# Low parts of the weights of 35 slabs moved from GpSimd to VectorE, and the decays of the second mixer spread by a one-pass product of three parts

### What is the reference?

```python
def first_block(x, meta_tokens, norm1_w, w_in, ..., w_out, norm2_w, ffn_w_up, ...):
    h = jnp.concatenate([meta, x], axis=1)                    # 272 tokens
    u = rmsnorm(h, norm1_w[l])
    proj = u @ w_in[l]
    hg_q, hg_f, hg_i, hg_g, m2_z, m2_xbc, m2_dt = jnp.split(proj, PROJ_SPLITS, axis=-1)
    out_a = hgrn2_mixer(hg_q, hg_f, hg_i, hg_g, lbs[l], hg_norm_w[l])
    out_b = mamba2_mixer(m2_z, m2_xbc, m2_dt, ...)
    h = h + jnp.concatenate([out_a, out_b], axis=-1) @ w_out[l]
    h = h + conv_glu_ffn(rmsnorm(h, norm2_w[l]), ...)
    ...

def mamba2_mixer(z, xbc, dt_pre, ...):
    xbc = silu(causal_dwconv(xbc, conv_w, conv_b))            # 4 taps
    dt = softplus(dt_pre + dt_bias)
    a_cum = cumsum(dt * -exp(a_log), per chunk)
    seg = a_cum[:, :, :, None] - a_cum[:, :, None, :]
    l_mat = exp(where(causal, seg, -inf))
    y_diag = einsum('bnijgh,bnjghp->bnighp', cb[..., None] * l_mat, x * dt)
    ...
```

### Which lines change?

The low parts of slabs 0 to 34 become a VectorE operation; those of slabs 35 to 136 stay with GpSimd. They get a stage of their own ("low"), which for slabs 1 to 34 is put one step of the list behind the rounding of the half. The accumulated decays [16, 272] are taken apart once into three parts of the one-pass type, which lie at rows 0, 32 and 64 of one tile (other rows zero); a second tile holds three copies of the identity in the same rows. The spread of a head is then one product over 80 rows in the one-pass type in place of one over 16 rows in full float32.

```diff
+def low_engine(n, half):
+    return "vector" if n < 35 else "pool"
 ...
             put("split", n, half)
+            if low_engine(n, half) == "pool":
+                put("low", n, half)
+            elif n == 0:
+                put("low", n, half)
+            else:
+                later(("low", n, half), 1)
 ...
+        ac_mid = place("m2_ac_mid", [M2H, T1], R, cur)
+        ac_parts, pick = place("m2_ac_parts", [80, T1], R, cur), place("m2_pick", [80, M2H], R, cur)
 ...
 # TensorE, m_spread
-                    mm(banks[4][:, 0:T1], con_("ident", M2H, M2H)[:, h:h + 1].to_broadcast([M2H, P]), DT[1][:], True, True
+                    mm(banks[4][:, 0:T1], pick[:, h:h + 1].to_broadcast([80, P]), ac_parts[:], True, True
                        ).then_inc(S["m_spread"])
 ...
 # ScalarE, once
+                    fn(ac_parts[0:M2H, :], DT[1][:], ACT.Copy).then_inc(S["dt_a"])
+                    for r in (0, 32, 64):
+                        fn(pick[r:r + M2H, :], con[r:r + M2H, CON["ident"] + r:CON["ident"] + r + M2H], ACT.Copy
+                           ).then_inc(S["dt_a"])
+                    fn(ac_mid[:], DT[2][:], ACT.Copy).then_inc(S["dt_a"])
+                    fn(ac_parts[32:32 + M2H, :], ac_mid[:].bitcast(F), ACT.Copy).then_inc(S["dt_a"])
 # VectorE, once
+                tt(s_[:], e[:], ac_parts[0:M2H, :].bitcast(F), SUB).then_inc(S["dt_v"])
+                tt(ac_parts[64:64 + M2H, :], s_[:], ac_mid[:].bitcast(F), SUB).then_inc(S["dt_v"])
 ...
 # VectorE
-                if kind == "split" and a[0] <= 1:
+                if kind == "low" and low_engine(*a) == "vector":
                     n, half = a
                     c = half_of(slabs[n], half)
-                    v.wait_ge(*at("high", *stage))
-                    tt(w_low[n][:, c], raw[n][:, c], w_high[n][:, c].bitcast(F), SUB).then_inc(S["low_first"])
+                    v.wait_ge(*at("high", "split", n, half))
+                    tt(w_low[n % NSPLIT][:, c], raw[n % NRAW][:, c], w_high[n % NSPLIT][:, c].bitcast(F), SUB
+                       ).then_inc(S["low_vector"])
```

More of the change, by code:

```diff
@@ L436, in m2_dt @@
         put("dt", 6)
+        yield
+        put("dt", 7)
+        yield
+        put("dt", 8)
     def m2_scores():
@@ L648, in of @@
         if kind == "split":
-            return {"high": 1, ("low" if at[0] >= 2 else "low_first"): 1}
+            return {"high": 1}
+        if kind == "low":
+            return {"low_" + low_engine(*at): 1}
         if kind == "mm":
@@ L670, in of @@
         if kind == "dt":
-            return {"dt_v": (1, 3, 1, 9, 5, 0, 4)[at[0]], "dt_a": (2, 0, 0, 0, 1, 0, 0)[at[0]], "dt_p": int(at[0] == 5)}
+            return {"dt_v": (1, 3, 1, 9, 5, 0, 4, 1, 1)[at[0]], "dt_a": (2, 0, 0, 0, 1, 0, 0, 5, 1)[at[0]],
+                    "dt_p": int(at[0] == 5)}
         if kind == "a_turn":
@@ L884, in evicted, with lowered @@
             return at("evict", "read", *tile_of[kind, arg])
+        def lowered(n, half):
+            return at("low_" + low_engine(n, half), "low", n, half)
         def tile_done(n, i):
@@ L1039, in sync_program @@
                         sp.wait_ge(*at("high", "split", old, 1))
-                        sp.wait_ge(*at("low" if old >= 2 else "low_first", "split", old, 1))
+                        for half in range(2):
+                            sp.wait_ge(*lowered(old, half))
                     for c0, w, src, p0, p1 in s.pieces:
@@ L1082, in tensor_program @@
                     mm(o, hi[:, k, c0:c0 + m], x2, False, False)
-                    pe.wait_ge(*at("low" if n >= 2 else "low_first", "split", n, half))
+                    pe.wait_ge(*lowered(n, half))
                     ins = mm(o, lo[:, k, c0:c0 + m], x1, False, end)
@@ L1196, in tensor_program @@
                         pe.wait_ge(*at("head_v", "head_out", HEADS - 1, 3))
-                    mm(banks[4][:, 0:T1], con_("ident", M2H, M2H)[:, h:h + 1].to_broadcast([M2H, P]), DT[1][:], True, True
+                    pe.wait_ge(*at("dt_a", "dt", 8))
+                    pe.wait_ge(*at("dt_v", "dt", 8))
+                    mm(banks[4][:, 0:T1], pick[:, h:h + 1].to_broadcast([80, P]), ac_parts[:], True, True
                        ).then_inc(S["m_spread"])
@@ L1490, in scalar_program @@
                     fn(heads16[:, 2:3], heads16[:, 1:2], ACT.Exp).then_inc(S["dt_a"])
+                elif kind == "dt" and a[0] == 7:
+                    act.wait_ge(*at("dt_v", "dt", 4))
+                    act.wait_ge(S["zeros"], 9)
+                    act.wait_ge(L["con"], 16)
+                    fn(ac_parts[0:M2H, :], DT[1][:], ACT.Copy).then_inc(S["dt_a"])
+                    for r in (0, 32, 64):
+                        fn(pick[r:r + M2H, :], con[r:r + M2H, CON["ident"] + r:CON["ident"] + r + M2H], ACT.Copy
+                           ).then_inc(S["dt_a"])
+                    act.wait_ge(*at("dt_v", *stage))
+                    fn(ac_mid[:], DT[2][:], ACT.Copy).then_inc(S["dt_a"])
+                elif kind == "dt" and a[0] == 8:
+                    act.wait_ge(*at("dt_a", "dt", 7))
+                    fn(ac_parts[32:32 + M2H, :], ac_mid[:].bitcast(F), ACT.Copy).then_inc(S["dt_a"])
                 elif kind == "m_xcopy":
@@ L1913, in dt_step @@
                     ts(nacT[0:rows, c0:c0 + w], banks[STAT][0:rows, 48 + c0:48 + c0 + w], -1.0, MUL).then_inc(S["dt_v"])
+            elif step == 7:
+                v.wait_ge(*at("dt_a", "dt", 7, back=4))
+                tt(s_[:], e[:], ac_parts[0:M2H, :].bitcast(F), SUB).then_inc(S["dt_v"])
+            elif step == 8:
+                v.wait_ge(*at("dt_a", "dt", 7))
+                v.wait_ge(S["zeros"], 9)
+                tt(ac_parts[64:64 + M2H, :], s_[:], ac_mid[:].bitcast(F), SUB).then_inc(S["dt_v"])
         def read(v, stage, tt, ts, stt):
@@ L2027, in gpsimd_program @@
             pool = Engine(engine)
-            started = False
             for stage in order:
@@ L2036, in gpsimd_program @@
                     engine.tensor_tensor(square_to("n1", k), H[:, k, :], H[:, k, :], MUL).then_inc(S["square_g"])
[L2037 to L2044, removed]
+                elif kind == "split" and a == (2, 0):
+                    for t in (kinv[:], kend[:], v_[:], score[0][:], score[1][:], mpad[:, 0, 0:3], mpad[:, 1, 0:3],
+                                  ac_parts[:].bitcast(F), pick[:].bitcast(F)):
+                        engine.memset(t, 0.0).then_inc(S["zeros"])
+                elif kind == "low" and low_engine(*a) == "pool":
+                    n, half = a
+                    c = half_of(slabs[n], half)
+                    pool.wait_ge(*at("high", "split", n, half))
                     engine.tensor_tensor(w_low[n % NSPLIT][:, c], raw[n % NRAW][:, c], w_high[n % NSPLIT][:, c].bitcast(F), SUB
-                                         ).then_inc(S["low"])
+                                         ).then_inc(S["low_pool"])
                 elif kind == "square" and a[0] == "g":
```

### What did one profiled run look like?

The page is one execution under the profiler, slowest core; times in us unless marked ns, Lnnn a source line. Parts: engine busy times, 40 slices in busy tenths (PEclk is TensorE's granted clock), DMA queues, the critical chain, the costliest instruction groups (busy, mean ns, idle before and its releaser), DMA issues.

```text
span 1033.8 us, 18077 instructions
## 1 busy us (share of the span) xinstructions
PE 956.2 (92%) x7302; PEld 902.1 (87%) x7302; DVE 586.8 (57%) x1237; ACT 541.2 (52%) x920; POOL 655.6 (63%) x314
## 2 busy tenths in 40 slices
PE   4789999996989799999999978989999999999996
PEld 3789999985778589999999967878889999999996
DVE  5856667657877555666652158764434656666211
ACT  5346555554454457666655554344544676566432
POOL 6454354534445367888878764755656978888881
PEclk9889999988989989999999979999999999999998
DMA  9332323232232226555545934534425656555531
GB/s 287 118 123 83 122 83 123 82 111 74 68 116 82 81 97 214 188 198 170 187 160 178 209 83 122 156 90 122 124 82 174 213 168 202 183 192 166 184 113 41
DMA packets 169426, 143.88 MB, mean 139 GB/s; under 512 B 15232, under 2 KB 167040, under 8 KB 169344
## 3 DMA queue, kind: packets, MB, share of 16 engines
q1 hardware_dynamic: 167840, 140.41, 44.1%
q10 hardware_dynamic: 1504, 2.33, 0.7%
HBM read 141.68 MB, written 1.05 MB: 138 GB/s over the span
## 4 chain that ended last, share of the span: by engine, by line
PE 72%; DVE 16%; ACT 7%; issue 4%; DMA 0%; POOL 0%; ACTq 0%; DVEq 0%; SPq 0%
PE bank L1054 70%; DVE m_cv L1568 2%; ACT w_high L1307 2%; ACT L1307 1%; DVE sco L1568 1%; DVE H L1568 1%; DVE hg_qdec L1562 1%; DVE relu L1565 1%; DVE m_SEG L1565 1%; DVE hg_q L1568 1%; DVE XL L1568 1%; DVE m_Y L1568 1%; DVE hg_state L1568 0%; DVE m_pad L1562 0%; DVE m_MT L1568 0%
## 5 line engine op out<-in xcount | busy, mean ns | idle before, releaser
L2045 POOL TENSOR_TENSOR w_low<-w_raw,w_high 128x1024 fp32r<-128x1024 f32 (+3 forms) x270 | 631.1, 2361 | 302.8 <-ACT w_high L1307 302.6
L1054 PE MATMUL bank<-XH,w_high 128*128 128x256 f32 (+3 forms) x1480 | 444.2, 300 | 15.1 <-ACT XH L1307 9.3
L1054 PE MATMUL bank<-XH,w_low 128*128 128x256 f32 (+3 forms) x1480 | 426.8, 288 | 3.0 <-DVE w_low L1562 3.0
L1054 PE MATMUL bank<-XL,w_high 128*128 128x256 f32 (+3 forms) x1480 | 426.8, 288 | 1.0 <-DVE XL L1568 0.9
L1307 ACT ACTIVATE w_high<-w_raw 128x1024 fp32r<-128x1024 f32 (+4 forms) x274 | 266.5, 1014 | 97.0 <-PE bank L1054 95.2
L1054 PEld LDWEIGHTS bank<-XH,w_high 128*128 128x128 f32 (+1 forms) x1480 | 285.5, 193 | 29.4 <-ACT w_high L1307 9.3
L1054 PEld LDWEIGHTS bank<-XL,w_high 128*128 128x128 f32 (+1 forms) x1480 | 285.2, 193 | 3.9 <-DVE XL L1568 2.3
L1054 PEld LDWEIGHTS bank<-XH,w_low 128*128 128x128 f32 (+1 forms) x1480 | 285.3, 193 | 3.8 <-DVE w_low L1562 3.2
L1568 DVE SCALAR_TENSOR_TENSOR ff_cv<-bank,vec,ff_cv 128x256 f32<-128x256 f32 (+2 forms) x176 | 85.0, 483 | 42.2 <-ACT ff_cv L1307 38.9
L1054 PE MATMUL bank<-AH,w_high 128*128 128x256 f32 x352 | 100.0, 284 | 1.4 <-DVE bank L1562 1.4
L1054 PE MATMUL bank<-AH,w_low 128*128 128x256 f32 x352 | 99.6, 283 | 0.0
(11 more groups left out here) (268 smaller groups left out, 1359.1 us busy)
## 6 DMA issues: line engine op xcount, KB each, us to landing
w_raw<-in_w_in SPq DMA_DIRECT2D x26, 1024.0 KB, 5.2
w_raw<-in_ffn_w_up SPq DMA_DIRECT2D x22, 1024.0 KB, 5.1
w_raw<-in_w_up SPq DMA_DIRECT2D x22, 1024.0 KB, 5.0
w_raw<-in_w_in SPq DMA_DIRECT2D x39, 512.0 KB, 5.0
w_raw<-in_w_out SPq DMA_DIRECT2D x8, 1024.0 KB, 5.1
w_raw<-in_ffn_w_down SPq DMA_DIRECT2D x8, 1024.0 KB, 5.3
w_raw<-in_w_down SPq DMA_DIRECT2D x8, 1024.0 KB, 5.1
w_raw<-in_w_o SPq DMA_DIRECT2D x4, 1024.0 KB, 5.1
```

Of the source, the lines that this page charges most:

```text
L1054: return engine.matmul(o, lhsT, rhs, start=start, stop=stop, skip_group_check=True)
L2045: engine.tensor_tensor(w_low[n % NSPLIT][:, c], raw[n % NRAW][:, c], w_high[n % NSPLIT][:, c].bitcast(F), SUB).then_inc(S["low"])
```

### What were the times without the change?

| what | before |
|---|---|
| median of 3 runs (lowest to highest) | 1038.7 us (1038.34 to 1039.08) |
| the profiled execution: its time, its span | 1035.75 us, 1033.8 us |
| granted TensorE clock, mean | 0.957 |
| busy over the span: TensorE, VectorE, ScalarE, GpSimd | 92%, 57%, 52%, 63% |
| GpSimd's w_low operations | 631.1 us, 270 operations, mean 2361 ns |
| chain that ended last, by engine | TensorE 72%, VectorE 16%, ScalarE 7% |
| of it: VectorE's convolution taps of the second mixer (m_cv) | 2% of the span |

### What happened to the run time?

Change in run time: -1.0%.

| what | before | after |
|---|---|---|
| median (lowest to highest) | 1038.5 us (1033.0 to 1039.1) | 1026.4 us (1023.8 to 1028.2) |
| ratio to before, 95% interval | | 0.9895 (0.9862 to 0.9929) |
| profiled execution: time, span | 1035.75, 1033.8 us | 1028.23, 1026.5 us |
| VectorE, GpSimd busy | 586.8, 655.6 us | 606.0, 497.2 us |
| granted TensorE clock, mean | 0.957 | 0.962 |

The change makes the kernel about 12 us faster by the medians. Timed a second time beside other runs, the same kernel took 1025.1 us, 0.9888 (0.986 to 0.9915).

The account below looks back on a forecast made before the run. TensorE was taken to bound the first mixer, and VectorE to hold up TensorE in the second mixer's heads. Gains of 10, 6 and 5 to 6 us against 8 us lost gave minus 14 us: 1024.5 us, range 1009 to 1037.

Parts of the forecast that it names:

- The mechanism: First 390 us: GpSimd low parts lengthen VectorE operations; m_MT groups take 3.04 us beside one, 0.91 us without.
- 60 to 70 us: VectorE: time given back by taps and the mixers' other SBUF-only operations, so its total rises by only about 10 us.
- Where it would act: First 390 us; little in the TensorE-bound first mixer, more in the second mixer's heads, where VectorE holds up TensorE.
- 16 us for operations that are no longer lengthened: VectorE operations on the chain: about 10 us from convolution taps, about 6 from first-mixer gates and m_MT.
- 8 us for low parts that stand in VectorE's order: VectorE: low parts just ahead of an operation TensorE waits for cost about 8 us.
- The spread's 5 to 6 us: Second mixer's heads, TensorE: the one-pass spread saves 0.35 us for each of 16 heads.
- The slower way: Heads' stretches: little given back, VectorE needs 56.7 us in 52 and becomes the limit; about 1050 us; slower 0.16.

### Why was the prediction right in sum and wrong in its terms?

**The main cause.** The kernel became 12 us faster (1038.5 to 1026.4 us) because GpSimd's low parts had lengthened VectorE's operations, and VectorE's own low parts cost less than that. Against the changed kernel with no low parts at all in slabs 2 to 34 (1000.3 us), making them on GpSimd without any product reading them took 1034.4 us, and making them on VectorE without any product reading them 1026.9 us: prices of 34 and 27 us. The two were timed in different sets of runs; by their ratios to the kernel before (0.9982 and 0.9894) they differ by 0.9% of the time, some 9 of the 12 us. What is left is no more than the new spread may bring by itself (0.9977, 0.9951 to 1.0003).

**The mechanism was the forecast one.** The prediction said that VectorE operations get longer while GpSimd makes a low part, and that they would be short again. A tap of the second mixer's convolution took 480 to 2607 ns before and 480 to 504 ns after, and some 60 us of the 79 us added to VectorE were given back, where 60 to 70 us were expected. The prediction put the 66 added low parts of about 1.2 us at 75 us, though 66 times 1.2 is 79, as measured; with that and a return at the low end of its estimate, VectorE's busy time rose by 19 us in place of 10. VectorE operations that read one of their inputs from PSUM were not lengthened: the m_seg operations of 272 columns, which subtract the decays, took 491 ns before and 492 ns after. The Trainium skill says in SBUF — State Buffer, section "SBUF: two separate sides", that GpSimd and VectorE share a pair of ports under "an exclusive lock, not a bandwidth split", and that a VectorE operation with two SBUF inputs blocks against a GpSimd one that reads SBUF. This trace agrees: the longest tap, 2607 ns, is about the length of one GpSimd low part (2404 ns).

**Where it would act came out, for a reason that holds only in part.** The prediction left the first mixer out, since TensorE was busy there for 50.55 of 52 us at full clock. The whole gain did come later: in the profiles the first m_pad operation of the second mixer starts at 192.6 us before and 194.0 us after, and the mixers' last product at 389.1 and 382.6 us. With the move made in the second half of the slabs alone the kernel took 1027.4 us (0.991), in the first half alone 1032.1 us (0.9959), and with no move but the new spread 1034.2 us (0.9977). But the first mixer was not out of reach of the low parts. The stretch that was read, 155 to 207 us, is its dense end; in the first 100 us TensorE was busy for 76.64 us at a clock of 0.90. With no low parts the first m_pad started at 183.5 us, some 10 us earlier. The change won nothing there because the low parts cost as much on VectorE as on GpSimd.

**Two terms were mis-sized, and it was luck that their errors cancelled.** The prediction credited 16 us for operations that are no longer lengthened, counting the taps on the chain of waits and a few others; GpSimd's low parts cost 34 us in all. It charged 8 us for low parts that stand in VectorE's order; they cost 25 to 27 us. The net of 8 us was near the measured 9 us only because both were short by about 18 us. The step that failed was the same on both sides: operations found just ahead of a TensorE wait on one chain were counted, and the price of the low parts is larger and wider. Some 10 us of it lie in the first mixer on either engine, as told above, and the rest from the second mixer on. A part of it may be paid through TensorE's clock, which the sum left out: from 190 to 258 us the granted clock was 0.88 before, 0.87 after and 0.95 with no low parts. How much that makes was not measured. In neither case was it the low part itself that TensorE waited for, since leaving it unread changed nothing that the intervals separate.

**The spread's 5 to 6 us did not come.** With the one-pass spread alone the kernel took 0.9977 of the time (0.9951 to 1.0003), some 2 us less. On top of the moved low parts it brought nothing: 1021.5 us (0.9858) with the float32 spread, 1025.1 us (0.9888) with the one-pass spread, with intervals that overlap. Two steps failed. The prediction took TensorE's time in the stretch of the second mixer's heads as time on the path; with the float32 spread done three times, one of them showed only about 0.31 us on the path, while TensorE's wait for m_seg shrank by 5 us. And it left out the making of the three parts: VectorE and ScalarE pass them back and forth ahead of the first head, and an operation for which TensorE waits there, hg_kend, came 2.25 us later (56.22 us for 53.97).

**The slower way did not happen.** VectorE was to become the limit in the heads' stretch, 258 to 310 us, with 56.7 us of work in 52 us: its 42.19 us of before and twelve low parts more. It had 38.01 us there, and 40.58 us in a second execution, with 8 and 10 low parts. The first half of that rival, that little would be given back, was false. In its other half it had a point: what the low parts do in VectorE's order cost 25 to 27 us, far more than the forecast charged.

**What stays open.** VectorE's idle time ahead of low parts, 34.2 us, is not the price by itself: with the low parts three steps behind the rounding it fell to 13.0 us and the time to 1021.1 us (0.9862), no more than the intervals allow for nothing; with five steps it was zero and the kernel took 1034.6 us. How the 25 us divide into occupied time, order and a lower clock was not settled. Nor was a version run with the parts of the spread made elsewhere. The fastest ratio of a complete kernel, 0.9849 (0.9827 to 0.987), came with three steps and the float32 spread.

### What carries over to other kernels?

Before work is shared out between GpSimd and VectorE, look at the minimum and the maximum of VectorE's operations whose inputs all lie in SBUF: a maximum as long as a GpSimd operation says that moving the work to VectorE may cost less than leaving it. Price such a move by two runs in which the work is made and not read, one on each engine, and one in which it is not made, instead of counting operations on one chain. And when a product is made shorter by preparing its operands, look at where the preparation stands in each engine's order.

### What did the runs show of the hardware beyond what was expected?

Two executions of the changed kernel have spans of 1026.5 and 1021.9 us with the same list of instructions. The granted clock of 207 to 258 us and 258 to 310 us differs, 0.83 and 0.90 in the one,

```profile
207.00:258.00 51.00, 43.22 (x281) 40.27 (x279) 34.30 (x76) 23.68 (x46) 5.33 (x6) 0.83 0.31 101
258.00:310.00 52.00, 42.28 (x269) 36.76 (x269) 38.01 (x91) 25.84 (x54) 4.00 (x4) 0.90 0.25 82
```

0.87 and 0.93 in the other.

```profile
207.00:258.00 51.00, 42.93 (x289) 39.87 (x287) 36.82 (x86) 24.86 (x50) 5.33 (x6) 0.87 0.32 103
258.00:310.00 52.00, 43.99 (x291) 37.53 (x291) 40.58 (x94) 27.31 (x56) 3.99 (x4) 0.93 0.24 82
```

TensorE has gaps in both stretches, and these means lie between its two levels, 2.4 GHz (1.00) and 1.2 GHz (0.50): it spent a part of each stretch at the lower one. In the dense first mixer the clock is 1.00 in both executions. So a difference of a few microseconds between two profiles of this kernel says nothing of a change.
